# Order of the score matmuls in a fused two-block attention kernel: upper and lower half rows interleaved, or one after the other

### What is the reference?

```python
def stick_breaking_attention(q, k, v, valid):      # 8 heads of 64
    for blk in range(L // BLOCK):
        z = einsum('bqhd,bkhd->bhqk', q[:, q0:end], k[:, :end]) * scale
        mask = (s[None, :] < t[:, None]) & valid[None, :end]
        log_beta = log_sigmoid(z)
        log_1m = where(mask, log_beta - z, 0.0)
        suffix = ...                               # reverse cumsum of log_1m, shifted by one
        w = where(mask, exp(log_beta + suffix), 0.0)
        outs.append(einsum('bhqk,bkhd->bqhd', w, v[:, :end]))

def sliding_window_sink_attention(q, k, v, sinks, valid):   # 16 query heads, 2 key heads of 64
    scores = einsum('bnqhgd,bnkhd->bnhgqk', qb, kb) * scale
    scores = where(mask, scores, -inf)
    probs = softmax(concatenate([scores, sink], -1))[..., :-1]
    o = einsum('bnhgqk,bnkhd->bnqhgd', probs, vb)
```

### What was edited?

The same matmuls are issued in another order. In `sb_scores` all of half r = 0 (two score products, two masks, the meta product) now comes ahead of all of half r = 1. In `sw_scores` each half's mask comes directly ahead of its first score product, and for b = 0 a half's meta scores and key scores follow each other; the four heads are taken as half 0, half 1, half 0, half 1.

```diff
@@ sb_scores
-            halves = [slice(64 * r, 64 * r + 64) for r in range(2)]
-            for r, rows in enumerate(halves):
+            for r in range(2):
+                rows = slice(64 * r, 64 * r + 64)
                 nc.tensor.matmul(ps[:, s + r, 0:T], sbkT[rows, p, 0:P], sbqT[rows, p, :], start=True, stop=False, **mmx)
-            for r, rows in enumerate(halves):
                 nc.tensor.matmul(ps[:, s + r, T:3 * P], sbkT[rows, p, P:T], sbqT[rows, p, P:T], start=False, stop=False, **mmx)
-            for r in range(2):
                 nc.tensor.matmul(ps[:, s + r, 0:P], identb[:, :], sbm[:, :], start=False, stop=False, **mmx)
                 nc.tensor.matmul(ps[:, s + r, T:3 * P], identb[:, :], sbm[:, :], start=False, stop=False, **mmx)
-            for r in range(2):
                 mm = nc.tensor.matmul(ps[0:META, meta, r * T:r * T + T], sbkTm[:, p, r, :], sbqT[:, p, :],
                                       start=(r == 0), stop=False, **mmx)
@@ sw_scores
-            for r in range(2):
-                nc.tensor.matmul(ps[:, s + r, :].rearrange("p (u n) -> p u n", u=2), identb[:, :],
-                                 swm[:, b:b + 1, :].to_broadcast([P, 2, T]), start=True, stop=False, **mmx)
-            for pair in range(2):
-                tile, c = 4 * g + 2 * half + pair, pair * T
-                queries = [(slice(64 * r, 64 * r + 64), swqT[64 * r:64 * r + 64, tile, b * P:b * P + P]) for r in range(2)]
+            for n in range(4):
+                rows, tile = slice(64 * (n % 2), 64 * (n % 2) + 64), 4 * g + 2 * half + n // 2
+                c, bank = n // 2 * T, s + n % 2
+                if c == 0:
+                    nc.tensor.matmul(ps[:, bank, :].rearrange("p (u n) -> p u n", u=2), identb[:, :],
+                                     swm[:, b:b + 1, :].to_broadcast([P, 2, T]), start=True, stop=False, **mmx)
+                qT = swqT[rows, tile, b * P:b * P + P]
                 if b == 0:
-                    for r, (rows, qT) in enumerate(queries):
-                        nc.tensor.matmul(ps[:, s + r, c:c + META], qT, swkT[rows, g, T:TM], start=False, stop=False, **mmx)
-                    for r, (rows, qT) in enumerate(queries):
-                        mm = nc.tensor.matmul(ps[:, s + r, c + P:c + T], qT, swkT[rows, g, 0:P], start=False, stop=True, **mmx)
+                    nc.tensor.matmul(ps[:, bank, c:c + META], qT, swkT[rows, g, T:TM], start=False, stop=False, **mmx)
+                    mm = nc.tensor.matmul(ps[:, bank, c + P:c + T], qT, swkT[rows, g, 0:P], start=False, stop=True, **mmx)
                 else:
-                    for r, (rows, qT) in enumerate(queries):
-                        mm = nc.tensor.matmul(ps[:, s + r, c:c + T], qT, swkT[rows, g, 0:T], start=False, stop=True, **mmx)
+                    mm = nc.tensor.matmul(ps[:, bank, c:c + T], qT, swkT[rows, g, 0:T], start=False, stop=True, **mmx)
             mm.then_inc(sc_filled, 1)
```

### What does the profiler show before the change?

One profiled execution on the slowest core, in us unless ns is written; L12 is line 12 of the kernel. 1 busy time (PEld: TensorE's weight loads), 2 busy tenths in 40 slices (PEclk: granted clock), 3 DMA queues, 4 the chain that ended last, 5 costly groups with the idle time before them and its releaser, 6 DMA issues.

```text
span 1496.9 us, 19207 instructions
## 1 busy us (share of the span) xinstructions
PE 1452.9 (97%) x7540; PEld 1241.2 (83%) x7540; DVE 1123.1 (75%) x985; ACT 909.3 (61%) x778; POOL 136.1 (9%) x119
## 2 busy tenths in 40 slices
PE   6999999999998999999999999999999989999998
PEld 6868999888687888888888888888887769778886
DVE  6985555379888888888888888888887974645455
ACT  5654334255556677777777677767776655645553
POOL 3600000036002000000000000000026210000000
PEclk9999999999999999999999999999999999999999
DMA  9448985453449999999999999999999935333241
GB/s 320 158 144 268 319 271 210 127 175 137 155 153 354 373 384 382 363 402 354 372 391 346 406 363 369 392 355 397 378 359 403 337 130 168 113 117 127 95 170 55
DMA packets 118810, 407.67 MB, mean 272 GB/s; under 512 B 5824, under 2 KB 31600, under 8 KB 118752
## 3 DMA queue, kind: packets, MB, share of 16 engines
q1 hardware_dynamic: 114576, 392.84, 71.7%
q0 software_dynamic: 3104, 10.22, 1.9%
q10 hardware_dynamic: 1072, 3.80, 0.6%
HBM read 400.02 MB, written 18.87 MB: 280 GB/s over the span
## 4 chain that ended last, share of the span: by engine, by line
PE 80%; DVE 11%; DMA 3%; issue 3%; ACT 2%; POOL 0%; ACTq 0%; SPq 0%; DVEq 0%; POOLq 0%
PE ps L472 22%; PE ps L474 22%; PE ps L473 22%; DVE low L456 3%; DVE yT L1959 3%; DVE low L462 1%; DMA raw<-in_moe_wu 1%; PE ps L2638 1%; PE ps L2311 1%; DMA raw<-in_moe_wg 1%; ACT high L451 1%; PE ps L2273 1%; DMA xs<-xn,row_idx 1%; DVE xn L1896 1%; ACT high L445 1%
## 5 line engine op out<-in xcount | busy, mean ns | idle before, releaser
L462 DVE TENSOR_TENSOR low<-raw,high 128x2816 fp32r<-128x2816 f32 (+1 forms) x168 | 522.5, 3127 | 96.5 <-ACT high L451 96.4
L451 ACT ACTIVATE high<-raw 128x2816 fp32r<-128x2816 f32 (+1 forms) x168 | 428.6, 2561 | 108.5 <-PE ps L474 50.9
L472 PE MATMUL ps<-high,xTm_hi 128*128 128x384 f32 (+2 forms) x1144 | 423.5, 370 | 10.2 <-DVE low L456 4.0
L473 PE MATMUL ps<-low,xTm_hi 128*128 128x384 f32 (+2 forms) x1144 | 418.6, 366 | 0.0
L474 PE MATMUL ps<-high,xTm_lo 128*128 128x384 f32 (+2 forms) x1144 | 418.6, 366 | 0.0
L456 DVE TENSOR_TENSOR low<-raw,high 128x2816 fp32r<-128x2816 f32 (+2 forms) x72 | 203.0, 2826 | 71.9 <-ACT high L445 71.8
L472 PEld LDWEIGHTS ps<-high,xTm_hi 128*128 128x128 f32 x1144 | 215.3, 188 | 46.0 <-DVE low L456 5.4
L445 ACT ACTIVATE high<-raw 128x2816 fp32r<-128x2816 f32 (+2 forms) x72 | 168.5, 2343 | 120.5 <-PE ps L474 97.2
L474 PEld LDWEIGHTS ps<-high,xTm_lo 128*128 128x128 f32 x1144 | 215.3, 188 | 28.0
L473 PEld LDWEIGHTS ps<-low,xTm_hi 128*128 128x128 f32 x1144 | 215.3, 188 | 27.7
L472 PE MATMUL ps<-high,eT_hi 128*128 128x512 f32 x352 | 141.2, 401 | 1.0 <-DVE low L462 1.0
(11 more groups left out here) (421 smaller groups left out, 1785.4 us busy)
## 6 DMA issues: line engine op xcount, KB each, us to landing
raw<-in_moe_wg SPq DMA_DIRECT2D x64, 1408.0 KB, 8.3
raw<-in_moe_wu SPq DMA_DIRECT2D x64, 1408.0 KB, 9.1
raw<-in_moe_wd SPq DMA_DIRECT2D x48, 1536.0 KB, 8.5
rawb<-in_w_in SPq DMA_DIRECT2D x25, 1024.0 KB, 5.1
raw<-in_w_in SPq DMA_DIRECT2D x16, 1024.0 KB, 6.9
raw<-in_moe_wd SPq DMA_DIRECT2D x16, 1024.0 KB, 8.4
raw<-in_ffn_wg SPq DMA_DIRECT2D x8, 1408.0 KB, 10.2
raw<-in_ffn_wu SPq DMA_DIRECT2D x8, 1408.0 KB, 9.5
```

What stands on the lines that cost most here:

```text
L451: nc.scalar.activation(high[:, j % SPLITS, 0:n], raw[:, j % RAWS, 0:n], ACT.Copy).then_inc(hi_made, 1)
L462: nc.vector.tensor_tensor(low[:, j % SPLITS, 0:n], raw[:, j % RAWS, 0:n], f(high[:, j % SPLITS, 0:n]), ALU.subtract).then_inc(lo_made, 1)
L472: nc.tensor.matmul(out, xh, wh, start=first, stop=False)
L473: nc.tensor.matmul(out, xh, wl, start=False, stop=False)
```

### How fast was the old version?

| | |
|---|---|
| median of 3 runs | 1497.64 us (1497.49 to 1498.89) |
| the profiled execution's own time | 1498.89 us |
| its span | 1496.9 us |
| TensorE busy | 1452.9 us (97%) |
| VectorE busy | 1123.1 us (75%) |
| ScalarE busy | 909.3 us (61%) |
| chain that ended last | PE 80%, DVE 11%, DMA 3%, issue 3%, ACT 2% |

### Faster or slower?

Change in run time: +0.73%.

| | before | changed |
|---|---|---|
| median | 1497.57 us (4 runs) | 1506.61 us (1506.43 to 1509.72, 4 runs) |
| ratio | | 1.0073, 95% interval 1.0055 to 1.009 |
| profiled execution: time, span | 1498.89, 1496.9 us | 1509.72, 1508.9 us |
| TensorE busy | 1452.9 us | 1463.8 us |

The change made the kernel slower by 10.9 us by the ratio (8.2 to 13.5), 9.0 us by the medians of the table. In all, 37 executions of the changed kernel were timed, from 1502.32 to 1513.75 us with a median of 1508.14 us, so the four of the table lie rather low. The forecast was 4.2 us. A later set of runs gave 1508.28 against 1497.02 us, ratio 1.0069 (1.0045 to 1.0092).

The account below looks back on a forecast made before the run. TensorE was taken as the bound around the change; lost overlap of 1.7 + 0.85 + 1.2 us and 0.5 us for turns, about 4.2 us over 1497.64, gave 1501.8 us, range 1499.6 to 1503.9.

Parts of the forecast that it names:

- The direction and the place: From 1362 to 1400 us TensorE is busy throughout, so what the change adds there reaches the end; slower by over 0.2%: 0.73.
- how much the halves overlap: In score calls, the second instruction of one 64-row matmul runs beside the first of its other-half neighbour; L1268: five 0.21 us slots.
- 1.7 + 0.85 + 1.2: Lost overlap in us, four calls each: `sb_scores` 1.7, `sw_scores` second token block 0.85, first token block 1.2.
- the turns: More frequent turns between bf16 masks and fp32 matmuls may add 0.5 us in all.
- The rival of the forecast: 64-row matmuls merely quicker singly, or later VectorE waits take up the delay: time stays 1497.7 us; within 0.2%: 0.25.

### Why was the prediction wrong?

**What cost the time.** The forecast was 1501.8 us, 4.2 us more than before; the changed kernel took 1506.61 us. The four calls of `sb_scores` and the eight of `sw_scores` on TensorE, which is busy nearly throughout (97%), grew from 21.45 to 31.50 us, 10.05 us in all; measured for the kernel were 10.9 us by the ratio (8.2 to 13.5). The cause is the full-height matmuls (masks, meta products) that the new order puts between the two row halves. They end the common run of the halves (5.9 us) and they add turns between kinds of matmul (4.1 us). With them taken out again and the new order of the 64-row matmuls left, the kernel took 1497.41 us against 1497.02. With `sb_scores` alone in the new order it took 5.2 us more than before (4.2 in the trace), with `sw_scores` alone 7.0 us (5.85 in the trace).

**The direction and the place were right.** The forecast was slower, because TensorE bounds the attention stage and lost overlap can't hide. The trace agrees: TensorE's wait ahead of the stick-breaking scores is 1.2 us before and after, and from the first `sb_scores` to the last matmul 9.94 us more pass in a second profile of the changed kernel, nearly all of the 10.05 us.

**The step that failed first: how much the halves overlap.** The forecast read the eight 64-row instructions of a block 1 call, 1.06 us together, as five slots of 0.21 us, each matmul overlapping its neighbour by one instruction. The runs show whole overlap: two instructions of one half alone take 0.63 us and four of both halves take 0.63 us. The 1.06 us are four slots and about 0.2 us for coming from a full-height matmul. The trace of before spoke against the forecast's rule: by it the four instructions of 128 columns in `sb_scores` would take three slots of 0.11 us, 0.33, and they took 0.22, two slots. A pair lost thus costs more: 5.9 us over the calls, where the forecast had 1.7 + 0.85 + 1.2 = 3.75. Nor is the overlap tied to direct neighbours: with all score matmuls of one half ahead of those of the other, and no full-height matmul between, only the block 0 calls of `sw_scores` grew (2.17 us against 1.62), and the kernel took 1499.56 us against 1497.19.

**The step that failed worst: the turns.** The forecast gave 0.5 us for all further turns between full-height and 64-row, bf16 and fp32 matmuls. A kernel with as many turns as the changed one, but with both halves side by side, took 1501.11 us against 1497.19, and its calls grew by 4.1 us in the trace: 0.41 us for each `sb_scores` and 0.31 us for each `sw_scores`. That is eight times the term. The hint stood in the trace of before: in `sb_scores` the 128-column scores, behind their like, took 0.22 us. The 256-column scores, twice the columns, should then take 0.43; behind a full-height product they took 0.63.

The Trainium skill, page "TensorEngine Tiling (Array Packing)", Key Properties, says that a change of the tiling mode, unlike a change of the tile, drains TensorE. By that rule a mask between the halves costs a drain on each side; the trace agrees with a cost there, some 0.1 us on the way out (the mask behind 64-row scores takes 0.32 us, behind a full-height product 0.21) and 0.2 us on the way in.

Between two full-height matmuls, a bf16 mask and the fp32 meta product, the trace shows a step as well (starts 0.15 us apart, where two masks start 0.06 apart). The meta product changes the type and has only 16 columns of weights, so this step alone doesn't say which of the two costs the time.

**The rival of the forecast,** that the 64-row matmuls don't overlap or that later waits take up the delay, falls on both counts: four instructions of both halves take the 0.63 us of two, and the waits stayed at 1.2, 0.3 and 0.3 us.

**How far the turns can be split.** The change of type isn't needed for their cost. In the kernel before, a full-height fp32 product follows the 64-row fp32 scores of block 1:

```profile
1369.84 0.38 PE L1268 MATMUL ps<-swkT,swqT 64*128 64x256 f32 x2
1370.15 0.33 PE L1281 MATMUL ps<-small,prob 128*128 128x128 f32 x1
```

The starts are 0.31 us apart, where these scores follow each other at 0.22, and in the changed kernel a bf16 mask starts as far behind such scores, 0.31 us. In the kernel with both halves side by side, 64-row scores come directly behind the fp32 meta product, and the way in costs 0.2 us as it does behind a bf16 mask. So a visit costs about 0.1 + 0.2 us in `sw_scores`, and in `sb_scores` 0.09 us more for the step from the mask to the meta product: 0.3 and 0.4 us, as measured (0.31 and 0.41). How much of the way in is the first weight load wasn't tried.

**What keeps the halves apart isn't told apart everywhere.** In block 1 a single mask and no more stands between the scores of the two halves, which is within the two places over which halves ran together without it, so there it is the mask and not the distance. That this mask also writes the bank to which the second half adds was not varied. In `sb_scores` two masks and the meta product stand between, and the distance alone might keep the halves apart.

### What carries over to other kernels?

Matmuls on rows 0 to 63 and on rows 64 to 127 ran in this kernel as a pair that costs the time of one, 0.63 us for two or four instructions. Keep both halves' 64-row matmuls together, with no more than two of one half in a row, and put everything full-height (masks by identity, full-height products) ahead of or behind the whole group: each further visit to the 64-row form cost 0.3 to 0.4 us, beside the overlap lost. When reading a chain, divide by the count: equal times for x2 and x4 say that two of the four were free. And check such a reading on a second row: here the 0.22 us of the 128-column scores would have refuted the rule of one overlapped instruction.

### What did the runs show of the hardware that was not expected?

- The overlap isn't tied to neighbours. With no full-height matmul between, and with two fp32 matmuls of one half in a row and then two of the other, the calls took 2.157 and 1.596 us, as interleaved (2.15 and 1.59). With four in a row the first two ran alone, and a call took 2.17 us instead of 1.62.
- Matmuls start out of program order. In the changed kernel, behind the second mask, the program has meta, key, meta, key, meta, key (L1260, L1261, ...) on halves 1, 1, 0, 0, 1, 1. The timeline has four instructions of meta matmuls first, then four of key matmuls. The records don't name the half; as the fours are pairs that start 0.01 us apart, they are read as both halves:

```profile
1346.82 0.41 PE L1260 MATMUL ps<-swkT,swqT 64*128 64x16 f32 x4
1347.07 0.48 PE L1261 MATMUL ps<-swkT,swqT 64*128 64x128 f32 x4
1347.37 0.29 PE L1260 MATMUL ps<-swkT,swqT 64*128 64x16 f32 x2
1347.52 0.47 PE L1261 MATMUL ps<-swkT,swqT 64*128 64x128 f32 x2
```

  The Trainium skill, page "TensorE: Matmul & The Clock Gate", Part 3, has matmuls start and end in strict program order, with only weight loads pulled ahead. Here the order of starts differs from the program's across the two row halves, and the measurement decides; that the ends differ too isn't shown, since they are modelled.
- The granted clock fell to 0.51 for 3.4 us near 1292 us in one of two profiles of the same program, and cost it about 1.4 us.
